# Pacing the loads of a decode loop by its tiles, in a hybrid decoder layer on eight cores

## The chip, the cores and the metric

The kernel runs on the eight cores of one Trainium2 chip, one program on each core. The time of a run is that of its slowest core, in microseconds (us) on the device. Every core has the same engines: PE (matmuls), DVE, ACT and POOL (vector, scalar and general work), and SP, which here only starts transfers. Each engine works through its own list of instructions in order; engines wait for each other by counting semaphores. A DMA that is issued from SP or POOL is moved by 16 DMA engines that all of a core's transfers share.

## The reference

One layer of a decoder for a prompt of 1024 tokens and for eight further sequences of one token each, which have 8192 earlier tokens in a paged cache. Cut to what matters here:

```python
def mla_queries(c_q, pos, g_q_a, w_uq, g_qn):
    q = (rms_norm(c_q, g_q_a) @ w_uq).reshape(...)          # 8 heads of 64 + 32
    q = concat([q[..., :64], apply_rope(q[..., 64:], ...)])
    return rms_norm(q, qk_gain(g_qn))

def mla_keys(ckv, kpe, w_uk, g_kn):
    k_nope = einsum('btc,chd->bthd', ckv, w_uk)
    return rms_norm(concat([k_nope, broadcast(kpe)]), qk_gain(g_kn))

h = rms_norm(x)
u, c_q, ckv, kpe = split(h @ w_in)            # 512, 384, 256, 32 columns
pool = causal trailing means of u over 2, 4, 8, 16 positions, minus u
decode: s = q . mla_keys(cache and new row); softmax; the latents summed by it; w_uv
prompt: causal attention over 1024 tokens with the same keys and queries
x1 = x + concat(norm(pool map), norm(attention)) @ w_o
y  = x1 + w_down(silu(conv3(gate)) * up)
```

## The kernel before, in words

Each core owns 128 prompt rows and one decode sequence. Its program has these stages.

1. **Own rows.** `own_part(n)` (L608) multiplies the core's rows by block n of `w_own`, eight matmuls each. Blocks 0 to 2 make the query latent `cq`; blocks 3 to 6 are the pooled columns. Five blocks (`EARLY`) have their place from the start, two come late. SP starts all weights in one list (L375 to L394). PE does parts 0 to 4, and DVE scales parts 3 and 4 into `uT` (`keep_own`, L1286).
2. **Queries.** 24 matmuls with `w_uq` (L635), a small sum for the decode query (L639), then the decode query folded through `w_ukT` (L715). In between PE transposes the first two cache tiles (L678 to L680).
3. **The decode loop.** 64 tiles of 128 cache rows and one tile for the new row. For tile t: PE transposes it (`turn`), ACT rounds it to a high part (`c_high`, L1066), DVE takes the low part (`c_low`, L1330 and L1331), and PE forms the keys and the raw scores from both (`keys`, L688, twelve matmuls), the last of which adds one to the semaphore `keyed`. So `keyed` is the number of tiles whose keys are done. ACT squares the keys (L1087) and copies the scores (L1088); DVE sums the squares (L1347).
4. **Work inside the loop.** At fixed tiles each engine does pieces of other stages: the late own parts, the query norm, the new row, squares of the prompt's rows (`token_squares`, L1092, on ACT from tile 34 on, one every third tile). For the query norm POOL squares all queries (`q_sq`, L476), and DVE, at its tile 7 and ahead of `c_low(8)`, waits for that (`q_squared`) before it rotates the queries in place (L1392).
5. After tile 64 come the prompt's latents, keys, attention, `w_o` and the feed-forward part.

The cache comes by eight gathers of eight tiles each, issued by POOL, each in two halves: `cache_a` (L460, the first four tiles and the rotary columns of all eight) and `cache_b` (L461, the other four). POOL does its other work between them, in the order of its program. The gathers share two semaphores, one for even and one for odd chunks, and `GATHERED` holds the count that says that a chunk has landed.

Before the change, chunk 0 is fetched when `w_uq` has landed, chunk 1 when the late own weights have landed, chunk 2 when `w_lat` has landed, all ahead of `q_sq`; chunks 3 to 5 follow the pool sums and the scaling of `w_lat`, and 6 and 7 follow the last product of the query chain. SP starts the late own weights, then `w_lat` and the seven constants, at once behind each other; then two blocks each of `x_nat` and `xT` when the queries are ready, and each further `x_nat` when ACT has squared the one two before it (L401). POOL stores two pooling states (`pool_own` and `pool_s`, L510 and L511) behind the products `dT` (L507, L508).

Of the kernel before, what the change touches and what calls it, by code (L numbers as in the profile page):

```python
# [41 lines left out]
QC = RQ // P  # L42
# [25 lines left out]
CHUNKS = PAST // CHUNK  # L68
# [11 lines left out]
OWN_ORDER = tuple(range(NG, OC)) + tuple(range(NG))  # L80
EARLY = QC + 2

GATHERED = ((0, 16), (1, 32), (0, 48), (1, 64), (0, 112), (0, 112), (1, 128), (1, 128))

FIRST = PER // 2 * RK + PER * DR


Q_SUMS_AT, NEW_AT, TOKENS_AT, HALO_AT, ROTARY_AT = 8, 22, 34, 44, 38

W_SPLIT_AT, X_SPLIT_AT, X_BUFS = 30, 58, 4  # L90
PT_BUFS = 4
# [72 lines left out]
def build(nc, io, stack):  # L164
# [196 lines left out]
    @block.sync  # L361
    def _(sp):
        sp.dma_start(xo[:, 0:DC // 2], io["xo"][:, 0:DC // 2]).then_inc(s["xo_in"], 16)
        sp.dma_start(xo[:, DC // 2:], io["xo"][:, DC // 2:]).then_inc(s["xo_rest_in"], 16)
        sp.dma_start(cols[:], io["cols"]).then_inc(s["cols_in"], 16)
        sp.dma_start(pages[:], io["pages"]).then_inc(own_in[0], 16)
        def own_weights(n):
            c = OWN_ORDER[n]
            if n == 0:

                half = DC * P // 2
                sp.dma_start(own_weight(n)[:, 0:half], io["w_own"][c][:, 0:half]).then_inc(s["first_in"], 16)
                sp.dma_start(own_weight(n)[:, half:], io["w_own"][c][:, half:]).then_inc(own_in[n], 16)
            else:
                sp.dma_start(own_weight(n), io["w_own"][c]).then_inc(own_in[min(n, EARLY)], 16)  # L375

        for n in range(EARLY):
            own_weights(n)
        for dst, name in ((q_rope[DN:P], "q_rope"), (w_uq[:], "w_uq")):
            sp.dma_start(dst, io[name]).then_inc(s["uq_in"], 16)  # L380
        for dst, name in ((ident[:], "ident"), (w_ukT[:], "w_ukT"), (w_uk[:], "w_uk")):
            sp.dma_start(dst, io[name]).then_inc(s["uk_in"], 16)

        sp.wait_ge(*gathered(0))
# [12 lines left out]
        sp.wait_ge(s["q_ready"], 1)
        for i in range(PT):
            if i >= 2:
                sp.wait_ge(s["xn_squared"], i - 1)  # L400
            sp.dma_start(x_nat[:, i % 2, :], io["x_nat"][i]).then_inc(x_nat_in[i % 2], 16)  # L401
            if i < 2:
                sp.dma_start(xT[i][:], io["xT"][i]).then_inc(xT_in[i], 16)
        for i in range(2, PT):
            if i == 2:

                sp.wait_ge(s["scored"], TILES // BATCH + 1)
            if i >= X_BUFS:
                sp.wait_ge(s["lat_done"], i - X_BUFS + 1)
            sp.dma_start(xT[i % X_BUFS][:], io["xT"][i]).then_inc(xT_in[i % X_BUFS], 16)  # L410

        sp.wait_ge(s["ctx_done"], 1)
        sp.dma_start(kT[DH:DH + 1, :, :], io["mask_row"]).then_inc(s["consts_in"], 16)

        sp.wait_ge(s["v_done"], PT)
        for d in range(DC):
            sp.dma_start(w_out(d), io["w_o"][d]).then_inc(w_o_in[d // 4], 16)


        for n in range(FC + DC * DOWN_PARTS):  # L420
# [20 lines left out]

    @block.gpsimd
    def _(pool):
# [10 lines left out]
        pool.wait_ge(s["cleared"], 4)  # L454


        def gather(*chunks, landed=None):
            for c in chunks:
                at = bass.IndirectOffsetOnAxis(ap=index[:, c:c + 1], axis=0)
                nc.gpsimd.indirect_dma_start(cache[:, c, 0:FIRST], None, io["cache_a"], at).then_inc(gathered(c)[0], 16)  # L460
                nc.gpsimd.indirect_dma_start(cache[:, c, FIRST:], None, io["cache_b"], at).then_inc(landed or gathered(c)[0], 16)  # L461

        pool.wait_ge(s["index_set"], 1)
        pool.wait_ge(s["uq_in"], 32)
        gather(0, landed=slot_in[2])
        pool.wait_ge(own_in[EARLY], 16 * (OC - EARLY))
        gather(1)
        pool.wait_ge(s["lat_w_in"], 16)
        pool.wait_ge(*gathered(0))
        gather(2)  # L470

        pool.wait_ge(s["q_kept"], len(GROUPS))
        pool.wait_ge(s["q_swapped"], len(GROUPS))
# [10 lines left out]
        step(nc.gpsimd.tensor_tensor(sum8[:, :, 7:W], sum4[:, 1:3, 7:W], sum4[:, 1:3, 3:W - 4], ALU.add))  # L484
        step(nc.gpsimd.tensor_tensor(sum16[:, 15:W], sum8[:, 1, 15:W], sum8[:, 1, 7:W - 8], ALU.add))

        nc.gpsimd.tensor_tensor(w_lat[:], w_lat[:], many("g_mix").unsqueeze(2).to_broadcast([P, DC, LAT]), ALU.mult)\
            .then_inc(s["w_lat_scaled"], 1)
        pool.wait_ge(*gathered(1))
        gather(3)  # L490
        pool.wait_ge(*gathered(2))
        gather(4, 5)
# [6 lines left out]
        step(nc.gpsimd.tensor_scalar(q_root[:], q_root[:], gqk[:], 1.0, ALU.mult, ALU.mult))  # L499
        pool.wait_ge(s["q_spun"], 2)  # L500
        nc.gpsimd.tensor_tensor(qT[0:DH], q_raw[:], q_root[:], ALU.mult).then_inc(s["q_ready"], 1)
        pool.wait_ge(*gathered(3))
        gather(6, 7)
        pool.wait_ge(s["q_ready"], 1)
        pool.wait_ge(s["consts_in"], 16 * CONSTS)
        for g, src in enumerate((sum2[:, 0, PRE:W], sum4[:, 0, PRE:W], sum8[:, 0, PRE:W], sum16[:, PRE:W])):
            step(nc.gpsimd.tensor_tensor(dT[:, g, 0:HALO + P], src, counts[:, g, :], ALU.mult))  # L507
        nc.gpsimd.tensor_tensor(dT[:, :, 0:HALO + P], dT[:, :, 0:HALO + P], uT[:, :, PRE:W], ALU.subtract).then_inc(s["sums_made"], 1)  # L508

        pool.dma_start(io["pool_own"], uT[:, :, W - HIST:W]).then_inc(s["states_stored"], 16)  # L510
        pool.dma_start(io["pool_s"], usT[:, :, 1:HIST + 1]).then_inc(s["states_stored"], 16)  # L511

# [2 lines left out]
        nc.gpsimd.tensor_tensor(w_lat_lo[:], w_lat[:], w_lat_hi[:].bitcast(F32), ALU.subtract).then_inc(s["x_lo_set"], 1)  # L515

        for c in range(CHUNKS + 1):
            if c >= 2:
                pool.wait_ge(s["kpe_summed"], c - 1)
            if c < CHUNKS:  # L520
                pool.wait_ge(*gathered(c))
                src = cache[:, c, rotary_at:FIRST].rearrange("p (k n) -> p k n", n=DR)
                nc.gpsimd.tensor_tensor(kpe_sq[:, c % 2], src, src, ALU.mult).then_inc(s["kpe_squared"], 1)
            else:
                pool.wait_ge(s["new_set"], 1)
                src = new_lat[:, RK:LAT]
                nc.gpsimd.tensor_tensor(kpe_sq[:, c % 2, 0, :], src, src, ALU.mult).then_inc(s["kpe_squared"], 1)
# [68 lines left out]
    def _(pe):  # L596
# [663 lines left out]
    def _(dve):  # L1260
# [35 lines left out]
        for k in range(QC):  # L1296
            last = stt(out=cqn[:, k, :], in0=cq[:, k, :], scalar=col("g_q_a", k), in1=cq_stat[2][:], op0=ALU.mult, op1=ALU.mult)
        last.then_inc(s["cq_normed"], 1)
        for n in range(QC, EARLY):
            dve.wait_ge(s["own_done"], n + 1)  # L1300
            keep_own(n)

        dve.wait_ge(s["uq_in"], 32)
        for g, (h0, n) in enumerate(GROUPS):
# [403 lines left out]
```

## Time and profile before

| | us |
|---|---|
| time, median of 3 runs | 412.51 (411.99 to 412.7) |
| the profiled execution's own time | 413.11 |
| its span on the slowest core (core 6) | 411.3 |
| spans of cores 0 to 7 | 410.2, 409.4, 400.3, 402.9, 404.2, 406.7, 411.3, 411.0 |
| PE busy on core 6 | 389.8 (95% of the span) |
| DVE, ACT, POOL busy | 235.9, 164.5, 109.8 |
| moved by DMA on core 6 | 68.20 MB, 166 GB/s over the span |

All rows are of this one execution. A row of the timeline has the start, the duration, the engine, the line, the operation, the destination and its sources, and in brackets how long the engine had been idle before it and what released it. Matmuls with f32 operands take two passes each, so x48 in a row is 24 matmuls. A row of windows has the stretch, its length, then the busy time and in brackets the instructions of PE, of its weight loads, of DVE, ACT and POOL, then the clock that TensorE was granted as a share of 2.4 GHz (0.50 is 1.2 GHz), the busy share of the 16 DMA engines, and GB/s.

### The profile page before, as it was taken

The page shows a single profiled execution, that of the slowest core. Times are in us where ns is not written, and L with a number is a line of the kernel's source. Part 1 is how long each engine was busy: PE and PEld are TensorE (multiplying, and loading weights), DVE is VectorE, ACT ScalarE, POOL GpSimd, SP SyncE. Part 2 cuts the span into 40 slices and gives each one's busy share as a digit, 9 for nine tenths or more (in the row PEclk, how much of TensorE's full clock was granted, in tenths as well). Part 3 has the DMA queues.
Part 4 walks back from the last instruction along what each step waited for, and adds up shares of the span by engine and source line. Part 5 has one row for each costly group of instructions (what it writes and reads, how often), then busy time and mean ns, then how long its engine had stood idle before and what let it go on. Part 6 is the DMA issues. An engine that isn't in the chain of part 4 may idle for free.

```text
span 411.3 us, 8356 instructions; the slowest of 8 cores (400.3 to 411.3 us)
## 1 busy us (share of the span) xinstructions
PE 389.8 (95%) x3250; PEld 363.0 (88%) x3250; DVE 235.9 (57%) x597; ACT 164.5 (40%) x451; POOL 109.8 (27%) x131
## 2 busy tenths in 40 slices
PE   5968998999989999999999898999999999999996
PEld 5867997998989999998698455699999999999995
DVE  2314484655857766669875246525688888881000
ACT  3113365656857776675357354342211111110000
POOL 2021295297421132465512033312011101110000
PEclk9986999999999999999999999999999999999999
DMA  8949916308953200730000019969899998669900
GB/s 211 323 169 241 333 67 218 128 2 240 214 129 104 67 2 0 187 124 0 21 0 2 0 44 281 349 217 296 261 289 291 296 291 241 194 201 267 300 17 19
DMA packets 16282, 68.20 MB, mean 166 GB/s; under 512 B 2145, under 2 KB 3921, under 8 KB 13169
## 3 DMA queue, kind: packets, MB, share of 16 engines
q1 hardware_dynamic: 13762, 58.01, 48.6%
q0 software_dynamic: 2480, 9.65, 7.5%
q8 instruction: 26, 0.43, 0.4%
q14 instruction: 14, 0.11, 0.1%
HBM read 66.87 MB, written 0.78 MB: 164 GB/s over the span
## 4 chain that ended last, share of the span: by engine, by line
PE 83%; issue 6%; ACT 3%; DMA 2%; DVE 2%; POOL 2%; SPq 1%; POOLq 0%; ACTq 0%; DVEq 0%
PE banks L688 21%; PE banks L969 10%; PE banks L1003 10%; PE banks L977 10%; PE banks L889 4%; PE banks L834 3%; PE banks L608 2%; DMA w_own<-in_w_own 2%; PE banks L758 2%; PE banks L759 2%; PE banks L848 2%; PE banks L762 2%; PE banks L789 2%; PE banks L635 2%; PE banks L680 2%
## 5 line engine op out<-in xcount | busy, mean ns | idle before, releaser
L688 PE MATMUL banks<-wk_hi,c_hi 128*128 128x260 f32 x260 | 58.5, 307 | 3.8 <-ACT d_raw L1088 2.2
L688 PE MATMUL banks<-wk_hi,c_lo 128*128 128x260 f32 x260 | 52.9, 285 | 0.0
L688 PE MATMUL banks<-wk_lo,c_hi 128*128 128x260 f32 x260 | 52.8, 285 | 0.0
L1347 DVE TENSOR_REDUCE d_ss<-sq_d 128x8 f32<-128x512 f32 x65 | 44.3, 682 | 4.0 <-ACT sq_d L1087 1.8
L688 PEld LDWEIGHTS banks<-wk_hi,c_hi 128*128 128x128 f32 x260 | 40.1, 191 | 5.7 <-ACT d_raw L1088 3.6
L1331 DVE TENSOR_TENSOR c_lo<-banks,c_hi 128x256 fp32r<-128x256 f32 x65 | 27.2, 420 | 29.7 <-ACT c_hi L1066 26.2
L969 PE MATMUL banks<-h2T,ring 128*128 128x131 f32 x352 | 43.4, 275 | 0.4 <-DVE x1T L1536 0.4
L977 PE MATMUL banks<-h2T,ring 128*128 128x129 f32 x352 | 42.9, 275 | 0.0
L969 PEld LDWEIGHTS banks<-h2T,ring 128*128 128x128 f32 x352 | 41.4, 190 | 0.6 <-DVE x1T L1536 0.6
L977 PEld LDWEIGHTS banks<-h2T,ring 128*128 128x128 f32 x352 | 41.0, 191 | 0.0
L688 PEld LDWEIGHTS banks<-wk_lo,c_hi 128*128 128x128 f32 x260 | 40.7, 191 | 0.0
L688 PEld LDWEIGHTS banks<-wk_hi,c_lo 128*128 128x128 f32 x260 | 40.5, 190 | 0.0
L1087 ACT ACTIVATE sq_d<-banks 128x512 f32<-128x512 f32 x65 | 39.0, 600 | 1.9 <-PE banks L688 1.9
L1003 PE MATMUL banks<-gT,ring 128*128 128x129 f32 x352 | 39.5, 274 | 0.0
L1003 PEld LDWEIGHTS banks<-gT,ring 128*128 128x128 f32 x352 | 39.4, 191 | 0.0
L1066 ACT ACTIVATE c_hi<-banks 128x256 fp32r<-128x256 f32 x65 | 24.8, 383 | 35.1 <-PE banks L680 35.1
L1256 ACT ACTIVATE sig<-acc 128x129 f32<-128x129 f32 x22 | 6.9, 312 | 62.7 <-DVE acc L1559 62.7
L589 POOL TENSOR_TENSOR normed<-acc,ffn_root 128x129 f32<-128x129 f32 x22 | 9.1, 412 | 73.2 <-DVE acc L1559 73.2
L532 POOL TENSOR_TENSOR x_lo<-xT,x_hi 128x1024 fp32r<-128x1024 f32 x8 | 19.4, 2426 | 21.2 <-ACT x_hi L1106 21.1
L1578 DVE TENSOR_TENSOR x1T<-x1T,banks 128x129 f32<-128x129 f32 x8 | 2.3, 290 | 34.4 <-PE banks L1003 34.4
L1565 DVE RECIPROCAL sig<-sig 128x129 f32<-128x129 f32 x22 | 21.1, 958 | 0.0
L563 POOL TENSOR_SCALAR probs<-probs,inv 128x1024 f32<-128x1024 f32 x9 | 10.1, 1118 | 32.6 <-DVE inv L1506 32.6
(321 smaller groups left out, 774.0 us busy)
## 6 DMA issues: line engine op xcount, KB each, us to landing
ring<-in_w_gu SPq DMA_DIRECT2D x22, 1024.0 KB, 7.0
ring<-in_w_down SPq DMA_DIRECT2D x16, 704.0 KB, 6.0
x_nat<-in_x_nat SPq DMA_DIRECT2D x8, 512.0 KB, 6.0
xT<-in_xT SPq DMA_DIRECT2D x8, 512.0 KB, 4.9
w_o<-in_w_o SPq DMA_DIRECT2D x7, 512.0 KB, 9.0
w_own<-in_w_own SPq DMA_DIRECT2D x4, 512.0 KB, 9.9
w_uq<-in_w_uq SPq DMA_DIRECT2D x1, 1536.0 KB, 16.2
w_lat<-in_w_lat SPq DMA_DIRECT2D x1, 1152.0 KB
```

The lines of the kernel that those rows point to most:

```text
L532: nc.gpsimd.tensor_tensor(x_lo[i % X_BUFS][:], xT[i % X_BUFS][:], x_hi[:, i % 2].bitcast(F32), ALU.subtract).then_inc(s["x_lo_set"], 1)
L688: last = nc.tensor.matmul(keys_of(t)[:, a, 0:SCORED], x[:, t % 3, ck, :], w[:, ck, a, :], start=(n == 0), stop=(n == len(terms) - 1))
L834: last = nc.tensor.matmul(out, x[:, ck, tile], w[:, ck, half, 0:NH // 2 * DN], start=(n == 0), stop=(n == last_term))
L889: last = nc.tensor.matmul(bank(O_BANK[d % O_BANKS])[:, 0:T], w_out(d)[:, k * P:(k + 1) * P], mixT[:, k, :], start=(k == 0), stop=(k == DC ...
L969: last = nc.tensor.matmul(bank(GATE_BANK(f))[:, 0:T], w[:, 0, k, :], h2T[:, k, :], start=(k == 0), stop=(k == DC - 1))
L977: last = nc.tensor.matmul(bank(UP_BANK(f))[:, 0:YW], w[:, 1, k, :], h2T[:, k, HALO:T], start=(k == 0), stop=(k == DC - 1))
L1003: last = nc.tensor.matmul(bank(6 + d % 2)[:, 0:YW], ring[:, n % RING, j * P:(j + 1) * P], gT[:, f, :], start=(f == 0), stop=(f == FC - 1))
L1066: run(c_hi[:, t % 3], bank(t % 2)[:, 0:2 * P].rearrange("p (c n) -> p c n", c=2), copy).then_inc(s["hi_done"], 1)
L1087: run(sq_d[:, t % 2, :].rearrange("p (a n) -> p a n", a=2), keys_of(t)[:, :, 0:SCORED - NH // 2], square).then_inc(s["squared"], 1)
L1331: tt(c_lo[:, t % 3], bank(t % 2)[:, 0:2 * P].rearrange("p (c n) -> p c n", c=2), c_hi[:, t % 3].bitcast(F32), ALU.subtract)\
L1347: vec.tensor_reduce(d_ss[:, t, :], sq_d[:, t % 2, :].rearrange("p (h d) -> p h d", d=DN), AX.X, ALU.add).then_inc(s["summed"], 1)
L1565: step(vec.reciprocal(z, z))
```

## The change

- **Own part 4.** Its weights are started by SP behind `w_uk`, no longer ahead of `w_uq`. PE does it after the small sum of the decode query, no longer ahead of the queries. DVE's `keep_own(4)` goes behind the low part of `w_uk`.
- **Paced loads on SP.** `w_lat` is started when `keyed` is 3, `g_kv` and `k_rope` at 9, `counts` and `w_pool` at 14, the two masks at 20, `w_uv` at 26. The loads of `x_nat` and `xT` stand behind these in SP's list.
- **Paced gathers on POOL.** From chunk 1 on each half has a tile to wait for, and chunk c also waits for chunk c-2 to have landed. Halves a and b are released at `keyed` 1 (b only) for chunk 1, then 5 and 7, 10 and 12, 16 and 18, 24 and 26, 28 and 30, 40 and 42. Chunk 2 still stands ahead of `q_sq`, chunk 6 stands ahead of the two stores, chunk 7 inside the loop of the rotary squares.
- DVE's sums of the rotary squares begin at tile 40, no longer at 38.

```diff
-GATHERED = ((0, 16), (1, 32), (0, 48), (1, 64), (0, 112), (0, 112), (1, 128), (1, 128))
+GATHERED = tuple((c % 2, 16 * (c // 2 * 2 + (1, 2)[c % 2])) for c in range(CHUNKS))
-Q_SUMS_AT, NEW_AT, TOKENS_AT, HALO_AT, ROTARY_AT = 8, 22, 34, 44, 38
+Q_SUMS_AT, NEW_AT, TOKENS_AT, HALO_AT, ROTARY_AT = 8, 22, 34, 44, 40
...
-        for n in range(EARLY):
+        for n in range(QC + 1):
             own_weights(n)
         for dst, name in ((q_rope[DN:P], "q_rope"), (w_uq[:], "w_uq")):
             sp.dma_start(dst, io[name]).then_inc(s["uq_in"], 16)
         for dst, name in ((ident[:], "ident"), (w_ukT[:], "w_ukT"), (w_uk[:], "w_uk")):
             sp.dma_start(dst, io[name]).then_inc(s["uk_in"], 16)
+        own_weights(QC + 1)
...
+        sp.wait_ge(s["keyed"], 3)
         sp.dma_start(w_lat[:], io["w_lat"]).then_inc(s["lat_w_in"], 16)
+        sp.wait_ge(s["keyed"], 9)
...
+        sp.wait_ge(s["keyed"], 26)
         sp.dma_start(w_uv[:], io["w_uv"]).then_inc(s["consts_in"], 16)
...
+        def gather(c, paces=(None, None)):
+            at = bass.IndirectOffsetOnAxis(ap=index[:, c:c + 1], axis=0)
+            if c >= 2:
+                pool.wait_ge(*gathered(c - 2))
+            if paces[0]:
+                pool.wait_ge(s["keyed"], paces[0])
+            nc.gpsimd.indirect_dma_start(cache[:, c, 0:FIRST], None, io["cache_a"], at).then_inc(gathered(c)[0], 16)
+            if paces[1]:
+                pool.wait_ge(s["keyed"], paces[1])
+            nc.gpsimd.indirect_dma_start(cache[:, c, FIRST:], None, io["cache_b"], at).then_inc(gathered(c)[0] if c else slot_in[2], 16)
...
         pool.wait_ge(own_in[EARLY], 16 * (OC - EARLY))
-        gather(1)
-        pool.wait_ge(s["lat_w_in"], 16)
-        pool.wait_ge(*gathered(0))
-        gather(2)
+        gather(1, (None, 1))
+        gather(2, (5, 7))
...
         last.then_inc(s["cq_summed"], 1)
         own_part(3, range(DC // 2, DC))
-        own_part(4)
...
         nc.tensor.matmul(bank(7)[0:DH, 0:NH], ones[0:DH, 0:DH], dec_sq[:], start=True, stop=True).then_inc(s["dec_done"], 1)
+        own_part(4)
...
         tt(wk_lo[:, :, :, cols_w], by_half(w_uk[:]), wk_hi[:, :, :, cols_w].bitcast(F32), ALU.subtract)
+        dve.wait_ge(s["own_done"], EARLY)
+        keep_own(QC + 1)
```

In the program's order, with the semaphores that a row waits for in brackets:

POOL around chunk 2 and the squares of the queries, before (`slot_in0` and `slot_in1` count landed chunks, `own_in5` the late own weights):

```order
L460 DMA cache_125<-in_cache_a,index_74 128x1280 [waits own_in5]
L461 DMA cache_125<-in_cache_b,index_74 128x1024
L460 DMA cache_125<-in_cache_a,index_74 128x1280 [waits slot_in0,lat_w_in]
L461 DMA cache_125<-in_cache_b,index_74 128x1024
L476 ISA
L476 TENSOR_TENSOR q_sq_136<-q_raw_134 96x1048 [waits own_kept,dec_ready,q_swapped,q_kept]
```

and of the change:

```order
L473 DMA cache_125<-in_cache_a,index_74 128x1280 [waits own_in5]
L476 DMA cache_125<-in_cache_b,index_74 128x1024 [waits keyed]
L473 DMA cache_125<-in_cache_a,index_74 128x1280 [waits keyed,slot_in0]
L476 DMA cache_125<-in_cache_b,index_74 128x1024 [waits keyed]
L489 ISA
L489 TENSOR_TENSOR q_sq_136<-q_raw_134 96x1048 [waits own_kept,dec_ready,q_swapped,q_kept]
```

The place of `q_sq` in POOL's list is the same; three of the gathers ahead of it now wait for a count of tiles, the last of them for 7.

PE from the queries to the first transposes, of the change (`dec_sq` is the decode query's squares, `own_in4` the weights of part 4):

```order
L648 MATMUL banks<-cqn_142,w_uq_147 128x131 [waits own_kept,uq_in,cq_normed]
L648 MATMUL banks<-cqn_142,w_uq_147 128x131 x23
L652 MATMUL banks<-dec_sq_79,ones_50 96x8 [waits own_squared]
L622 MATMUL banks<-hT_135,w_own_174 128x147 [waits own_in4]
L622 MATMUL banks<-hT_135,w_own_174 128x147 x7
L692 MATMUL banks<-ident_49,cache_125 128x128 [waits q_swapped,slot_in0,q_kept,uk_in]
```

The eight matmuls of part 4 stood directly ahead of the first of these rows before, at L608; now they stand between the sum and the first transpose.

## Rows read from the trace of the kernel before

**Rows 1.** Span and mean granted clock of two cores.

```profile
core 0: 410.2 us, clock 0.979
core 6: 411.3 us, clock 0.988
```

**Rows 2.** Windows of core 6: the decode loop and the rest; columns as told above.

```profile
37.50:165.00 127.50, 123.74 (x1011) 119.69 (x1012) 79.48 (x184) 79.78 (x246) 56.10 (x48) 0.99 0.46 128
165.00:411.30 246.30, 238.47 (x2065) 217.36 (x2065) 144.33 (x368) 76.10 (x184) 49.36 (x71) 1.00 0.59 175
```

**Rows 3.** Timeline of PE on core 6, from the own parts to the first keys.

```profile
17.36 3.16 PE L608 MATMUL banks<-hT,w_own 128*128 128x147 f32 x24
23.56 7.03 PE L635 MATMUL banks<-cqn,w_uq 128*128 128x131 f32 x48 [3.05 <-issue]
30.85 0.34 PE L639 MATMUL banks<-dec_sq,ones 96*96 96x8 f32 x2 [0.26 <-ACT dec_sq L1033]
...
33.32 3.58 PE L715 MATMUL banks<-q_dec,w_ukT 128*128 128x2 f32 x16 [1.26 <-DVE q_pe L1317]
```

**Rows 4.** Timeline of DVE on core 6, around 20 us.

```profile
19.49 0.89 DVE L1297 SCALAR_TENSOR_TENSOR cqn<-cq,cols,cq_root 128x131 f32<-128x131 f32 x3
```

**Rows 5.** Windows of core 6, 5 us each.

```profile
15.00:20.00 5.00, 5.00 (x42) 4.83 (x41) 1.89 (x7) 1.22 (x3) 0.00 (x0) 1.00 0.97 324
30.00:35.00 5.00, 3.35 (x21) 2.86 (x20) 3.65 (x13) 2.70 (x9) 0.00 (x0) 0.83 0.75 202
35.00:40.00 5.00, 4.92 (x22) 4.52 (x23) 1.05 (x5) 1.21 (x5) 1.87 (x2) 0.50 1.00 277
70.00:75.00 5.00, 3.98 (x31) 3.74 (x32) 3.15 (x7) 3.73 (x13) 0.00 (x0) 1.00 0.97 374
```

**Rows 6.** Timeline of POOL on core 6: second half of chunk 2, squares of the queries.

```profile
42.74 0.94 POOL L461 DMA_INDIRECT cache<-in_cache_b,index  x1 [0.30 <-issue]
50.48 1.93 POOL L476 TENSOR_TENSOR q_sq<-q_raw 96x1048 f32<-96x1048 f32 x1 [6.80 <-DVE uT L1286]
```

**Rows 7.** Timeline of DVE on core 6, tiles 7 and 8.

```profile
53.41 1.64 DVE L1392 TENSOR_TENSOR q_raw<-q_raw,q_rope 32x1048 f32<-32x1048 f32 x1
...
55.29 0.42 DVE L1331 TENSOR_TENSOR c_lo<-banks,c_hi 128x256 fp32r<-128x256 f32 x1
```

**Rows 8.** Timeline of PE on core 6: last keys of tile 6, first keys of tiles 8, 12, 16.

```profile
54.55 0.41 PE L688 MATMUL banks<-wk_hi,c_lo 128*128 128x260 f32 x2
...
56.61 0.48 PE L688 MATMUL banks<-wk_hi,c_hi 128*128 128x260 f32 x2
...
64.58 0.49 PE L688 MATMUL banks<-wk_hi,c_hi 128*128 128x260 f32 x2
...
70.48 0.51 PE L688 MATMUL banks<-wk_hi,c_hi 128*128 128x260 f32 x2 [1.34 <-issue]
...
74.66 0.49 PE L688 MATMUL banks<-wk_hi,c_hi 128*128 128x260 f32 x2
```

**Rows 9.** Windows of core 0: tiles 6 to 18, and behind its wait at tile 40.

```profile
50.00:80.00 30.00, 29.87 (x241) 28.55 (x240) 20.98 (x41) 19.34 (x61) 19.42 (x16) 1.00 0.40 121
120.00:125.00 5.00, 5.00 (x31) 5.00 (x31) 2.20 (x5) 2.28 (x8) 0.61 (x1) 0.66 0.29 97
```

**Rows 10.** Timeline of core 0 around tile 40: SP, POOL, ACT and PE.

```profile
105.30 19.09 SPq L401 DMA_DIRECT2D x_nat<-in_x_nat  x4
...
98.37 0.83 POOL L511 DMA_DIRECT2D out_pool_s<-usT  x1
...
117.22 1.06 ACT L1092 ACTIVATE x_nat<-x_nat 128x1024 f32<-128x1024 f32 x1 [2.21 <-DMA x_nat<-in_x_nat]
...
119.25 0.51 PE L688 MATMUL banks<-wk_hi,c_hi 128*128 128x260 f32 x2 [2.06 <-ACT d_raw L1088]
```

**Rows 11.** DMA issues of core 0, 0 to 130 us: destination, KB each, median us to landing.

```profile
x_nat<-in_x_nat SPq DMA_DIRECT2D x6, 512.0 KB, 6.3
out_pool_s<-usT POOLq DMA_DIRECT2D x1, 30.0 KB, 15.2
```

More of the change, by code:

```diff
@@ L386, in _ @@
             own_weights(n)
+        sp.wait_ge(s["keyed"], 3)
         sp.dma_start(w_lat[:], io["w_lat"]).then_inc(s["lat_w_in"], 16)
+        sp.wait_ge(s["keyed"], 9)
         sp.dma_start(g_kv[:], bass.AP(io["g_kv"].tensor, io["g_kv"].offset, [[0, P], [1, RK]])).then_inc(s["consts_in"], 16)
         sp.dma_start(k_rope[:], io["k_rope"]).then_inc(s["consts_in"], 16)
+        sp.wait_ge(s["keyed"], 14)
         sp.dma_start(counts[:], io["counts"]).then_inc(s["consts_in"], 16)
         sp.dma_start(w_pool[:], io["w_pool"]).then_inc(s["consts_in"], 16)
+        sp.wait_ge(s["keyed"], 20)
         sp.dma_start(causal[:], io["causal"]).then_inc(s["consts_in"], 16)
         sp.dma_start(halo_mask[:], io["halo_mask"]).then_inc(s["consts_in"], 16)
+        sp.wait_ge(s["keyed"], 26)
         sp.dma_start(w_uv[:], io["w_uv"]).then_inc(s["consts_in"], 16)
@@ L454, in _ @@
         pool.wait_ge(s["cleared"], 4)
[L457 to L461, printed above, removed]
+        def gather(c, paces=(None, None)):
[8 more added lines that the diff above has]
+            nc.gpsimd.indirect_dma_start(cache[:, c, FIRST:], None, io["cache_b"], at).then_inc(gathered(c)[0] if c else slot_in[2], 16)
         pool.wait_ge(s["index_set"], 1)
         pool.wait_ge(s["uq_in"], 32)
-        gather(0, landed=slot_in[2])
+        gather(0)
         pool.wait_ge(own_in[EARLY], 16 * (OC - EARLY))
-        gather(1)
-        pool.wait_ge(s["lat_w_in"], 16)
-        pool.wait_ge(*gathered(0))
-        gather(2)
+        gather(1, (None, 1))
+        gather(2, (5, 7))
         pool.wait_ge(s["q_kept"], len(GROUPS))
@@ L485, in _ @@
         step(nc.gpsimd.tensor_tensor(sum16[:, 15:W], sum8[:, 1, 15:W], sum8[:, 1, 7:W - 8], ALU.add))
+        gather(3, (10, 12))
+        pool.wait_ge(s["lat_w_in"], 16)
         nc.gpsimd.tensor_tensor(w_lat[:], w_lat[:], many("g_mix").unsqueeze(2).to_broadcast([P, DC, LAT]), ALU.mult)\
             .then_inc(s["w_lat_scaled"], 1)
[L489 to L492, printed above, removed]
+        gather(4, (16, 18))
         pool.wait_ge(s["q_guessed"], len(GROUPS))
@@ L501, in _ @@
         nc.gpsimd.tensor_tensor(qT[0:DH], q_raw[:], q_root[:], ALU.mult).then_inc(s["q_ready"], 1)
-        pool.wait_ge(*gathered(3))
-        gather(6, 7)
+        gather(5, (24, 26))
         pool.wait_ge(s["q_ready"], 1)
@@ L517, in _ @@
         for c in range(CHUNKS + 1):
+            if c == 2:
+                gather(7, (40, 42))
             if c >= 2:
@@ L1298, in _ @@
         last.then_inc(s["cq_normed"], 1)
-        for n in range(QC, EARLY):
-            dve.wait_ge(s["own_done"], n + 1)
-            keep_own(n)
+        dve.wait_ge(s["own_done"], QC + 1)
+        keep_own(QC)
         dve.wait_ge(s["uq_in"], 32)
```

1 line of the change is left out of this document (added).

## The prediction

> **What bounds the kernel now.** I read the spans of the cores first. The time is that of the slowest core: core 6, with core 0 only 1.1 us behind it [rows 1]. A gain on core 6 alone is worth that much at most; a loss on all cores counts whole. Then the windows: PE is busy for 123.74 of the 127.5 us of the decode loop and 238.47 of the 246.3 behind it, at full clock [rows 2]. So PE bounds both, and time comes or goes only where PE waits or is granted half its clock. The change ends with tile 42, so nothing behind the loop moves but by what the loop ends earlier or later. Last I followed PE through the start and the loop for idle time: ahead of the queries and of the folded decode query [rows 3], behind tile 12 on core 6 [rows 8], at tile 40 [rows 10].
>
> **The change part by part**, made first for core 6.
>
> *The weights of part 4 behind `w_uq`.* PE waited 3.05 us before the queries at 23.56 [rows 3]. `w_uq` has 512 KB less ahead of it, at the 324 GB/s of that stretch [rows 5] 1.6 us. The other input, `cqn`, is whole at 20.38 [rows 4], 3.2 us ahead, so it does not take over. **-1.6**; bounds 0 (the 16 DMA engines serve all queued loads together) and -3.05.
>
> *Part 4 between the sum and the first transposes.* 24 passes of this product took 3.16 [rows 3], so its 16 passes take 2.1. PE idled 1.26 before the folded query [rows 3]; that wait is on DVE's chain behind the sum and takes in some transposes which can follow it. Part 4 thus covers the wait and pushes what follows by some **+0.45**; bounds 0 and +0.84 (2.1 less 1.26). `keep_own(4)` goes ahead of the first `c_low`. It is smaller than the 128x256 subtraction, which took 0.42 [rows 7], and lies beside PE's 3.58 of folded query [rows 3]: nothing; without this cover 0.42.
>
> *The clock there.* From 30 to 35 the granted clock was 0.83 and from 35 to 40 0.50, which is 1.2 GHz [rows 5]: 0.17 and 0.50 of 5 us each, 3.35 us lost, after PE had idled before the queries and again before the folded query. With part 4 in the second gap PE works on; the first stays, shorter. I take **-2.0**, nearer to the whole loss than to none, as the low clock follows the second gap; bounds 0 and -3.35.
>
> *Chunk 2 ahead of `q_sq`.* This is the new wait. POOL issued that half at 42.74 and did `q_sq` from 50.48 to 52.41 [rows 6]. Now the half waits for `keyed` 7, the end of tile 6, 54.96 [rows 8]. Behind it come the issue (0.94) and `q_sq` (1.93) [rows 6]: 57.83 at the earliest. DVE waits for `q_sq` at its tile 7, and the product there and the low part of tile 8 behind it took from 53.41 to 55.71 [rows 7], 2.30: 60.13, with some 0.4 for the wakes of POOL, DVE and PE 60.5. PE began the keys of tile 8 at 56.61 [rows 8], and has nothing but transposes that doesn't need them. **+4.0** on every core; it needs no slow load, only the program's order. Bounds 3.5 (no time for wakes) and 4.5. Were PE at another place in its loop, the same difference would stand, as all of it counts from the end of tile 6.
>
> *The clock behind that wait.* At tile 40 core 0 idled 2.06 [rows 10] and was granted 0.66 in the next 5 us [rows 9]: 1.7 lost. Where core 6 idled 1.34 at 70.48 [rows 8] the clock stayed 1.00 [rows 5]. The new wait is longer than either: **+1.7**, bounds 0 and the 3.35 above.
>
> *Paced gathers and weights.* On core 6 tiles 8 to 12 took 7.97 us and tiles 12 to 16 10.08 [rows 8], while 374 GB/s were moved [rows 5]: chunks 3 to 5 were issued together, and PE waited. One half at a time, two tiles apart, and each some five tiles ahead of need, removes that: **-2.1** on core 6 (bounds 0, -2.1), 0 on core 0, which had 29.87 of 30 busy there [rows 9]. SP's waits hold back `x_nat` and `xT`, POOL's hold back the pool sums and the query chain. The end of that chain frees the first `x_nat` loads, which now follow `keyed` 26 and are needed at tile 34. Eight tiles at 1.96 (127.5 for 65, [rows 2]) are 15.7 us against 6.3 for one load [rows 11]: nothing, with that slack as its cover.
>
> *The third `x_nat` at tile 40.* ACT waited 2.21 for it, PE 2.06 behind ACT [rows 10], and 1.7 of clock followed: 3.8 on core 0. It was issued at 105.30, 6.9 us after the store of `pool_s` at 98.37 [rows 10], which took 15.2 to land [rows 11]. Now the stores stand behind chunk 6, whose second half waits for `keyed` 30, so they go out about three tiles and the issues before the load, some 4.5 us. Fewer gathers are under way then, but the stores are nearer. I take **0**; bounds -3.8 and, if the load slips by all the 2.4 us by which the stores move, +2.4. The Trainium skill, DMA: Bandwidth & Descriptors, Specifications, puts transfers below 512 B below line rate, since they are done as read-modify-write; the rows agree as far as 30 KB took 15.2 us and 512 KB 6.3 [rows 11]. By that rule the place of the stores would decide, not the bulk, and this term would be +2.4.
>
> **Sum.** Core 6: -1.6 +0.45 -2.0 +4.0 +1.7 -2.1 = +0.45, span 411.75. Core 0, whose start I take to gain as core 6's: -1.6 +0.45 -2.0 +4.0 +1.7 = +2.55, span 412.75. Core 0 becomes the slowest, 1.45 above 411.3. The profiled execution took 413.11, 1.8 above its span and 0.6 above the median; against the median of 412.51 the forecast is 412.51 + 1.45, **414.0 us**.
>
> **The rivals.**
> - *A: the wait at tile 40 goes (ends faster).* It decides where the load takes under 9.7 us: 11.9 from 105.30 to 117.22 less the 2.21 that ACT stood [rows 10]. For it: no pair of chunks is in flight beside the stores. Against: the stores come closer. Core 0 becomes -1.25; core 6, whose wait is of the same kind, about -1.2, so 411.3. The Trainium skill, the same page, Rules for kernel authors, says to issue a DMA early and wait late; this rival needs the later issue to win.
> - *B: the stores land on the load:* +2.4 on core 0, 416.4.
> - *C: the wait at tile 8 costs no clock.* PE has transposes in it, and on core 6 1.34 idle left the clock whole [rows 5, 8]. Core 0 +0.85, core 6 -1.25: 0.25 below 411.3, 412.3.
> - *D: A and C together:* core 0 -2.95, core 6 about as much: 409.6.
>
> That the change does not do what it says hardly can be: its waits stand in the order.
>
> **How the numbers follow.** The forecast 0.33, A 0.25, C 0.18, B 0.12, D 0.12. About 0.2%, 0.8 us, is what a measurement of this kernel can tell from no change. A and D are faster: 0.37. C is the same: 0.18. The forecast and B are slower: 0.45. The range goes from just below D to just above B, 409.3 to 416.8, which leaves out the ends of the bounds (a full gain of clock at the start with D, a lost -1.6 with B). The slower cases alone would have 413.2 to 416.8.
>
> **What would show it.** In the profile after: `q_sq` behind a wait of POOL for `keyed`, starting about 1 us after the end of tile 6; DVE's rotation behind it; PE idle for some 4 us ahead of the keys of tile 8 on every core, and a clock below 1.00 in the windows behind. PE starting the queries 1.6 us earlier against `cqn`, no idle before the folded query, and a clock above 0.83 and 0.50 there. Tiles 12 to 16 at 8 us on core 6. ACT waiting for `x_nat` at tile 40 as before on core 0. Wrong it would be if the idle time at tile 8 were under 3 us, if core 0 were not slower than before, or if the windows behind tile 8 stood at 1.00.

## The result, and the profile after

The changed kernel took 415.57 and 415.74 us in the two executions that can be compared; the median over all four is 421.17, since the other two ran with a lower clock on several cores of one die, which is left out below. Against the kernel before, 412.56 in the median, the ratio is 1.0098, with a 95% interval of 1.0054 to 1.0141: slower by 4 us by the ratio, by 3 us by the two times against that median. The forecast was 414.0, range 409.3 to 416.8.

The profiled execution is that of 415.57. Spans and clocks by core, cut to four:

```profile
core 0: 404.7 us, clock 0.996
core 1: 413.8 us, clock 0.979
...
core 3: 404.0 us, clock 0.996
core 4: 413.5 us, clock 0.979
```

The cores lie 10 us apart, the slowest 2.5 above the slowest of before, core 6 [rows 1]. Cores 0 and 6, for which the prediction did its sums, took 404.7 and 406.6 (410.6 and 410.8 in the other execution), so neither is the slowest. Cores 0 and 3 are the only two without a wait at tile 40. I follow core 1, the slowest, through the stretches of the prediction, and say where core 6 differs. First the timeline of PE at the start:

```profile
20.78 7.32 PE L648 MATMUL banks<-cqn,w_uq 128*128 128x131 f32 x48 [1.97 <-DVE cqn L1311]
...
28.55 2.25 PE L622 MATMUL banks<-hT,w_own 128*128 128x147 f32 x16
31.18 1.84 PE L729 MATMUL banks<-q_dec,w_ukT 128*128 128x2 f32 x16
33.64 0.50 PE L702 MATMUL banks<-wk_hi,c_hi 128*128 128x260 f32 x2 [0.30 <-DVE q_rot L1358]
```

Part 4 now lies between the queries and the folded query, and the 1.26 us of idle time ahead of that [rows 3] are gone. The queries wait for `cqn`, no longer for their weights. The folded query took 1.84 where core 6 took 3.58 at the low clock before. The windows of core 1, with the columns of [rows 2], then two of core 6:

```profile
20.00:25.00 5.00, 4.22 (x22) 4.22 (x23) 1.11 (x5) 0.23 (x2) 2.16 (x2) 0.66 0.93 299
25.00:30.00 5.00, 4.74 (x41) 4.55 (x40) 2.22 (x8) 2.56 (x8) 0.00 (x0) 1.00 0.62 186
30.00:35.00 5.00, 4.70 (x40) 4.46 (x39) 3.53 (x12) 2.28 (x10) 0.94 (x1) 0.97 0.47 166
35.00:40.00 5.00, 5.00 (x33) 5.00 (x33) 1.58 (x5) 1.85 (x6) 0.94 (x1) 0.69 0.82 172
...
55.00:60.00 5.00, 3.21 (x16) 3.24 (x16) 4.91 (x9) 0.94 (x3) 4.76 (x4) 0.52 0.06 25
60.00:65.00 5.00, 5.00 (x33) 4.20 (x32) 1.59 (x3) 2.75 (x9) 1.05 (x3) 0.80 0.28 59
```

```profile
50.00:55.00 5.00, 1.77 (x13) 1.80 (x14) 3.73 (x6) 0.94 (x3) 4.84 (x5) 0.95 0.27 95
55.00:60.00 5.00, 5.00 (x29) 4.20 (x29) 3.03 (x6) 2.37 (x7) 1.83 (x3) 0.71 0.21 59
```

From 30 to 40 the clock cost core 1 0.03 and 0.31 of 5 us, 1.7, against 3.35 on core 6 before [rows 5]. From 55 to 65 it cost 0.48 and 0.20 of 5 us, 3.4, where before there was nothing. Core 6 itself was at 1.00 from 20 to 50 and lost 0.05 and 0.29 of 5 us behind tile 8, 1.7. By the same count five cores (0, 3, 5, 6 and 7) lost nothing at the start and 1.7 behind tile 8; cores 1, 2 and 4, the three slowest, lost 3.4 at each. What stands ahead of the loss at tile 8, on POOL, DVE and PE of core 1, and last a row of PE on core 6 before:

```profile
51.72 0.94 POOL L476 DMA_INDIRECT cache<-in_cache_b,index  x1 [2.17 <-PE banks L702]
52.77 1.94 POOL L489 TENSOR_TENSOR q_sq<-q_raw 96x1048 f32<-96x1048 f32 x1
...
54.74 1.25 DVE L1407 TENSOR_TENSOR q_raw<-q_raw,q_rope 32x1048 f32<-32x1048 f32 x1 [4.87 <-POOL q_sq L489]
...
52.71 0.40 PE L702 MATMUL banks<-wk_hi,c_lo 128*128 128x260 f32 x2
56.79 0.45 PE L693 MATMUL banks<-ident,cache 128*128 128x128 f32 x1 [3.68 <-DVE c_lo L1346]
...
57.11 0.78 PE L702 MATMUL banks<-wk_hi,c_hi 128*128 128x260 f32 x2
...
61.82 0.57 PE L702 MATMUL banks<-wk_hi,c_hi 128*128 128x260 f32 x2
```

```profile
59.12 0.49 PE L688 MATMUL banks<-wk_hi,c_hi 128*128 128x260 f32 x2
```

These rows are the chain that was forecast. POOL waits for PE, issues the half, squares the queries; DVE stood 4.87 us for that; PE ended the keys of tile 7 at 53.11 and began those of tile 8 at 57.11, 4.0 later, at half clock (0.78 for a first pair that took 0.48 in [rows 8]). Of the 4.0, 3.68 are idle time and the rest two transposes. All eight cores show this idle time of 3.68. From the first keys of tile 8 to those of tile 9 core 1 then took 4.71 (57.11 to 61.82), where core 6 before took 2.51 (56.61 in [rows 8] to 59.12): the low clock cost 2.2 there.

Tile 40 on core 1: SP, POOL, ACT and PE, then two windows and the DMA issues:

```profile
108.00 21.45 SPq L409 DMA_DIRECT2D x_nat<-in_x_nat  x4
...
107.37 0.90 POOL L523 DMA_DIRECT2D out_pool_s<-usT  x1
...
121.43 1.06 ACT L1106 ACTIVATE x_nat<-x_nat 128x1024 f32<-128x1024 f32 x1 [3.73 <-DMA x_nat<-in_x_nat]
...
123.45 0.80 PE L702 MATMUL banks<-wk_hi,c_hi 128*128 128x260 f32 x2 [3.56 <-ACT d_raw L1102]
```

```profile
120.00:125.00 5.00, 1.55 (x7) 1.55 (x8) 2.04 (x4) 2.80 (x8) 1.05 (x1) 0.84 0.75 169
125.00:130.00 5.00, 5.00 (x37) 5.00 (x37) 1.87 (x5) 2.88 (x9) 1.19 (x2) 0.82 0.35 132
```

```profile
out_pool_own<-uT POOLq DMA_DIRECT2D x1, 30.0 KB, 12.0
out_pool_s<-usT POOLq DMA_DIRECT2D x1, 30.0 KB, 13.4
```

The stores go out 0.6 us ahead of the third `x_nat`, not 6.9 as in [rows 10], and the load takes 13.4 us until ACT starts, not 11.9. ACT waits 2.3 to 4.7 us on six cores; before, it was 1.7 to 2.8 on four. Behind it, on core 1, the clock cost another 0.16 and 0.18 of 5 us, 1.7.

### The profile page after: what moved, and what is told of

It reads as the page before. It is cut to its first block, busy times and chain, and to the rows that moved or that the text cites. A ratio compares the mean times of both kernels' runs of the same rounds, so it can differ in the third digit from the quotient of the medians.

```text
span 413.8 us, 8361 instructions; the slowest of 8 cores (404.0 to 413.8 us)
## 1 busy us (share of the span) xinstructions
PE 391.9 (95%) x3250; PEld 365.6 (88%) x3250; DVE 235.6 (57%) x597; ACT 164.6 (40%) x451; POOL 110.7 (27%) x131
## 4 chain that ended last, share of the span: by engine, by line
PE 80%; issue 6%; DMA 5%; ACT 3%; POOL 3%; DVE 1%; SPq 1%; POOLq 0%; ACTq 0%; DVEq 0%
PE banks L702 19%; PE banks L983 10%; PE banks L1017 10%; PE banks L991 9%; PE banks L903 4%; DMA x_nat<-in_x_nat 3%; PE banks L848 3%; PE banks L622 3%; PE banks L772 2%; PE banks L773 2%; PE banks L862 2%; DMA w_own<-in_w_own 2%; PE banks L776 2%; PE banks L803 2%; PE banks L648 2%
## 5 line engine op out<-in xcount | busy, mean ns | idle before, releaser
L702 PE MATMUL banks<-wk_hi,c_hi 128*128 128x260 f32 x260 | 59.5, 311 | 4.0 <-ACT d_raw L1102 3.6
L702 PE MATMUL banks<-wk_hi,c_lo 128*128 128x260 f32 x260 | 53.9, 290 | 0.0
L702 PEld LDWEIGHTS banks<-wk_hi,c_hi 128*128 128x128 f32 x260 | 41.2, 196 | 5.1 <-ACT d_raw L1102 4.4
L702 PEld LDWEIGHTS banks<-wk_hi,c_lo 128*128 128x128 f32 x260 | 41.4, 194 | 0.0
L473 POOL DMA_INDIRECT cache<-in_cache_a,index x8 | 8.1, 1014 | 53.9 <-PE banks L702 24.9
L693 PE MATMUL banks<-ident,cache 128*128 128x128 f32 x64 | 18.9, 296 | 3.7 <-DVE c_lo L1346 3.7
```

The lines of the kernel that those rows point to most:

```text
L693: nc.tensor.transpose(out[:, 0:P], src[:, 0:P], ident[:])
L702: last = nc.tensor.matmul(keys_of(t)[:, a, 0:SCORED], x[:, t % 3, ck, :], w[:, ck, a, :], start=(n == 0), stop=(n == len(terms) - 1))
```

## The experiments

Each was timed against the kernel before on the same chip. The first four separate the two waits and the start. The squares of the queries ahead of chunk 2:

```diff
-        gather(2, (5, 7))
...
         nc.gpsimd.tensor_tensor(q_sq[:], q_raw[:], q_raw[:], ALU.mult).then_inc(s["q_squared"], 1)
+        gather(2, (5, 7))
```

> The changed kernel with one thing moved: POOL squares the queries ahead of the two halves of chunk 2, whose waits for 5 and 7 tiles stay. Theory (the wait at tile 8 is the order of POOL's list, and it costs the 4.0 us idle ahead of tile 8 and a low clock behind it): no idle time of PE over 1 us at tile 8 on any core, tiles 8 and 9 together back from some 10.5 us on core 1 to 4.2 as before, the time 4 to 6 us below that of the changed kernel (415.7), so 409.5 to 411.5. Rival (DVE is late at tile 7 for another reason, such as the late own parts): the idle time at tile 8 stays over 3 us and the time within 1 us of 415.7. The wait at tile 40 stays in either case.

Measured: 408.25 against 411.79, ratio 0.9897 (0.9828 to 0.9967). POOL and PE of core 6, and ACT at tile 40:

```profile
46.86 1.93 POOL L488 TENSOR_TENSOR q_sq<-q_raw 96x1048 f32<-96x1048 f32 x1 [9.98 <-DVE uT L1300]
...
53.00 0.48 PE L702 MATMUL banks<-wk_hi,c_hi 128*128 128x260 f32 x2
...
117.50 1.06 ACT L1106 ACTIVATE x_nat<-x_nat 128x1024 f32<-128x1024 f32 x1 [6.15 <-DMA x_nat<-in_x_nat]
```

The wait at tile 8 is gone on all cores, and the clock's loss with it: the order of POOL's list was its cause. The time lies below the expected 409.5 to 411.5. The wait at tile 40 stays, up to 6.15 us.

The two stores behind the rotary squares:

```diff
-        pool.dma_start(io["pool_own"], uT[:, :, W - HIST:W]).then_inc(s["states_stored"], 16)
-        pool.dma_start(io["pool_s"], usT[:, :, 1:HIST + 1]).then_inc(s["states_stored"], 16)
...
+        pool.dma_start(io["pool_own"], uT[:, :, W - HIST:W]).then_inc(s["states_stored"], 16)
+        pool.dma_start(io["pool_s"], usT[:, :, 1:HIST + 1]).then_inc(s["states_stored"], 16)
         pool.dma_start(io["lat_s"], new_lat[0:1, :]).then_inc(s["states_stored"], 16)
```

> The changed kernel with the two stores of the pooling states moved behind the loop of rotary squares, ahead of the store of the new latent. Theory B (the stores' small pieces delay the third load of x_nat): ACT's wait for x_nat at tile 40 (3.7 us on cores 1, 2 and 4, 4.7 on core 7) goes on every core, the load takes under 9 us, the slowest core gains 5 to 7 us, so 409 to 411. Rival (the gathers and the other loads of x_nat and xT are what it waits behind): the wait stays over 2 us on at least three cores, time within 1.5 us of 415.7. The wait at tile 8 stays in either case.

Each store is 512 runs of 15 values, 60 bytes, by the code. Measured: ratio 0.9947 (0.991 to 0.9985), times 409.22 to 410.23. DVE of core 0 at tile 8, and ACT there for the third `x_nat`:

```profile
53.54 1.25 DVE L1407 TENSOR_TENSOR q_raw<-q_raw,q_rope 32x1048 f32<-32x1048 f32 x1 [4.88 <-POOL q_sq L489]
...
116.39 1.08 ACT L1106 ACTIVATE x_nat<-x_nat 128x1024 f32<-128x1024 f32 x1
```

The second row has no wait in front, and none of the eight cores has one; the gathers and the other loads are all still there. So the wait at tile 40 comes from the stores.

Part 4 in its old place (its lines of the change's diff taken back):

> The changed kernel with own part 4, its weights and its scaling back in their old places; gathers and weights paced as in the change. Theory (the move of part 4 is what shortened the start: 1.6 by the weights, 2.0 by the clock, less 0.45): the keys of tile 2 end about 3 us later than in the changed kernel on most cores (cores 0, 3, 6 and 7 at 36 to 37 us there, before at 40 to 44), time 2 to 3.5 us above 415.7. Rival (the start is shorter since the held-back w_lat and constants leave the DMA engines to chunk 0): the end of tile 2 within 1 us of the changed kernel's.

Measured: 418.77, ratio 1.0136 (1.0057 to 1.0215), 3.1 above 415.7; the interval overlaps that of the changed kernel, so the time alone does not show it. The traces do: on the mean of the cores the keys of tile 2 end at 41.1, against 38.1 in the changed kernel and 40.8 before. PE of core 0:

```profile
31.84 3.30 PE L728 MATMUL banks<-q_dec,w_ukT 128*128 128x2 f32 x16 [1.26 <-DVE q_pe L1330]
```

The idle time of 1.26 and the slow folded query are back, with pacing in place. The shorter start is the move of part 4.

Both edits, squares first and stores late:

> Both edits together: the squares of the queries ahead of chunk 2, and the two state stores behind the rotary squares. Theory: neither the idle time at tile 8 nor the wait at tile 40 is left, spans of all cores within some 4 us of each other at 399 to 404, time 401 to 406, faster than both kernels. Rival (one wait hides the other, the load of x_nat would be late again as the loop comes to it 5 us sooner): a wait of over 2 us at tile 40 on some core, time 408 or more.

Measured: 403.32, ratio 0.9773 (0.9706 to 0.984), 8.5 below the kernel before; no core has a wait of PE over 0.8 us in the loop. The spans:

```profile
core 0: 403.1 us, clock 0.992
core 1: 400.2 us, clock 0.996
core 2: 397.4 us, clock 1.000
```

The next four ask what the pieces are worth without pacing, and how much of the stores it takes. The kernel before with the same edit of the stores:

> The kernel before with one thing moved: the two state stores go behind the loop of rotary squares. Theory (the stores delayed the third x_nat already before the change): ACT's wait for x_nat at tile 40, 1.7 to 2.8 us on cores 0, 1, 6 and 7, goes; spans of those four cores fall by 2 to 4 us, the time by about 2 to 4 to 408 to 410. Rival (before the change it was chunks 6 and 7, issued together just ahead): the waits stay, time within 1 us of before.

Measured: 410.47 against 411.18, ratio 0.9984 (0.9956 to 1.0013). ACT's wait for `x_nat` is gone on every core, yet the time can't be told from no change. Cores 4 to 7 are the slowest, with waits of PE at tile 6, 9 or 14 (407.3 on core 4, with 1.81 at tile 6 and 1.76 at tile 9), and waits of this kind stand in the kernel before too (core 5 idled 3.51 at 51.08, core 7 3.06 at 68.48). The mechanism was right, the gain was not: the waits of cores 4 to 7 hold the time where it was.

That with part 4 moved too (as in the change, with its weights and its scaling), and then part 4 alone:

```diff
         own_part(3, range(DC // 2, DC))
-        own_part(4)
...
         nc.tensor.matmul(bank(7)[0:DH, 0:NH], ones[0:DH, 0:DH], dec_sq[:], start=True, stop=True).then_inc(s["dec_done"], 1)
+        own_part(4)
```

> The kernel before with own part 4, its weights and its scaling where the change puts them, and the two state stores behind the rotary squares; no load or gather waits for a tile. Theory (pacing is worth what the gathers of chunks 1 and 3 to 5 cost behind each other, 2 to 5 us on cores 4 to 7, and the rest of the run with both edits is these two moves): the waits ahead of tiles 6 and 12 to 15 stay on some cores, spans of cores 4 to 7 some 2 to 5 us above those of the run with both edits, time 405 to 408. Rival (pacing gives nothing that the later tiles don't give back): 403 to 404 as there.

> The kernel before with only own part 4, its weights and its scaling where the change puts them. Theory: the keys of tile 2 end some 3 us sooner than before on the mean of the cores, as in the changed kernel against the run with part 4 in its old place (38.1 against 41.1); the wait at tile 40 stays on some cores; time 408.5 to 411. Rival (the start is shorter only while chunk 1 and w_lat wait for tiles): end of tile 2 within 1 us of before, time 411.5 to 413.

Measured: ratios 0.9976 (0.9958 to 0.9994) and 0.9978 (0.995 to 1.0007); 409.85 and 410.28 against 411.18. PE at tile 6, core 7 of the first and core 6 of the second:

```profile
51.16 0.45 PE L679 MATMUL banks<-ident,cache 128*128 128x128 f32 x1 [4.52 <-issue]
```

```profile
50.83 0.45 PE L679 MATMUL banks<-ident,cache 128*128 128x128 f32 x1 [3.89 <-issue]
```

Both rows are transposes of tile 8, the first of chunk 1, which PE does ahead of the keys of tile 6; in the code it waits there for that chunk to have landed, which the profile shows only as "issue". Five cores have this wait in the first run and seven in the second, of 1.2 to 4.52 us. So without pacing the loop comes to chunk 1 sooner than its data, and most of the start's gain is given back there. The first time lies 1.9 above what I expected at most, the second within it. In the second run the wait at tile 40 was not there, against the expectation, except for 0.23 on core 4; why the stores did not tell there stays open.

The run with both edits, but only `pool_s` late:

```diff
         pool.dma_start(io["pool_own"], uT[:, :, W - HIST:W]).then_inc(s["states_stored"], 16)
-        pool.dma_start(io["pool_s"], usT[:, :, 1:HIST + 1]).then_inc(s["states_stored"], 16)
...
+        pool.dma_start(io["pool_s"], usT[:, :, 1:HIST + 1]).then_inc(s["states_stored"], 16)
         pool.dma_start(io["lat_s"], new_lat[0:1, :]).then_inc(s["states_stored"], 16)
```

> The run with both edits, but only pool_s goes behind the rotary squares; pool_own stays behind chunk 6. It is half of the small pieces. Theory (the wait grows with the pieces that the load of x_nat has to share the DMA engines with): a wait at tile 40 on fewer cores and shorter than with both stores there (up to 6.3 us, on six cores), under 2.5 us; time 404 to 406.5. Rival (any store behind chunk 6 holds the load up as much, for instance by what it does to the queue): waits of 3 us and more on several cores, time 407 or more.

Measured: 403.59, just below the 404 to 406.5 expected, ratio 0.9836 (0.9793 to 0.9878). Two cores wait, the longer:

```profile
109.12 1.06 ACT L1106 ACTIVATE x_nat<-x_nat 128x1024 f32<-128x1024 f32 x1 [1.09 <-DMA x_nat<-in_x_nat]
```

Half of the pieces cost nearly nothing, both together up to 6.15 (the run with the squares first): the wait grows faster than the pieces.

The next three part the pacing of SP from that of POOL, and try another place for the stores. First all five waits of SP for `keyed` taken out, then all waits of the gathers for it, each from the run with both edits:

```diff
-        sp.wait_ge(s["keyed"], 3)
...
-        sp.wait_ge(s["keyed"], 9)
...
-        sp.wait_ge(s["keyed"], 14)
...
-        sp.wait_ge(s["keyed"], 20)
...
-        sp.wait_ge(s["keyed"], 26)
```

> The run with both edits, but SP waits for no tile: w_lat and the constants are started at once behind the late own weights, the gathers stay paced. Theory (what made PE wait at tile 6 for chunk 1 was w_lat and the constants in the DMA engines beside it): waits of 1 to 5 us at tile 6 on several cores, as in the run without any pacing, no wait at tiles 12 to 15; spans up by 1 to 5 us, time 405 to 408. Rival (the halves of chunk 2 beside chunk 1 made it wait): no wait at tile 6, time 403 to 404.

```diff
-            if paces[0]:
-                pool.wait_ge(s["keyed"], paces[0])
-            if paces[1]:
-                pool.wait_ge(s["keyed"], paces[1])
```

> The run with both edits, but no gather waits for a tile (chunk c still waits for chunk c-2 to have landed), SP's loads stay paced. Theory as above: no wait over 1 us at tile 6, since chunk 1 has the DMA engines to itself and chunk 2 stands behind the squares of the queries; the later chunks come sooner and nobody waits for them; time 403 to 405. Rival (it is the pacing of the gathers that takes away the waits ahead of tiles 6 and 12 to 15): waits there of 1 to 5 us on some cores, time 405 to 408.

Measured: 406.31, ratio 0.9863 (0.9823 to 0.9903), and 403.71, ratio 0.9789 (0.9748 to 0.983). PE of core 0 in the first:

```profile
48.38 0.30 PE L687 MATMUL banks<-ident,cache 128*128 128x128 f32 x1 [2.78 <-issue]
```

Six cores wait at tile 6 there, by 0.55 to 2.78; in the second none does, nor at tiles 12 to 15. So the useful part of the pacing is that `w_lat` and the constants keep out of the way of the cache until the loop runs. It is the waits at tile 6 that show this; the interval of the time just overlaps that of the run with both edits (0.9706 to 0.984). The waits of the gathers for a tile, which brought the wait at tile 8, give nothing that can be measured. Neither run has the waits at tiles 12 to 15, so which part took those away stays open; both keep the wait of each chunk for the one two before it. The Trainium skill, DMA: Bandwidth & Descriptors, Issuing engines are not separate DMA queues, says that transfers interleave on the same 16 engines whichever engine issued them; loads of SP that delay gathers of POOL by up to 2.78 us agree.

The run with squares first, and the stores ahead of chunk 6:

```diff
+        pool.dma_start(io["pool_own"], uT[:, :, W - HIST:W]).then_inc(s["states_stored"], 16)
+        pool.dma_start(io["pool_s"], usT[:, :, 1:HIST + 1]).then_inc(s["states_stored"], 16)
         gather(6, (28, 30))
-        pool.dma_start(io["pool_own"], uT[:, :, W - HIST:W]).then_inc(s["states_stored"], 16)
-        pool.dma_start(io["pool_s"], usT[:, :, 1:HIST + 1]).then_inc(s["states_stored"], 16)
```

> The run with the squares of the queries ahead of chunk 2, and the two stores directly behind the products dT, ahead of chunk 6 and not behind it; so they go out four tiles sooner, some 8 us. Theory (the wait at tile 40 goes with how near ahead of the third x_nat the stores are): waits at tile 40 under 2.5 us, on fewer than the seven cores that had up to 6.2; time 404 to 407 against 408.3. Rival (the place does not matter, as the pieces still share the DMA engines with the x_nat and xT ahead): waits as with the stores behind chunk 6, up to 6 us, time 407.5 to 409.

Measured: 408.44 and 409.32. Seven cores wait at tile 40, core 1 longest:

```profile
114.57 1.06 ACT L1106 ACTIVATE x_nat<-x_nat 128x1024 f32<-128x1024 f32 x1 [5.40 <-DMA x_nat<-in_x_nat]
```

My theory of the distance did not hold over the 3.5 us that the edit gave: on core 1 the stores went out at 95.00 and 95.73, 3.7 us ahead of the load at 99.47, where with the squares first alone they were 0.15 ahead, and the wait there was 5.40 against 1.36. The edit was to give 8 us, but `dT` waits for `w_uv`; a longer lead was not tried. What the load meets is in the windows of core 1, 3 us each, of this run and then of the one with both edits:

```profile
99.00:102.00 3.00, 3.00 (x28) 3.00 (x27) 2.40 (x8) 2.16 (x8) 2.69 (x2) 1.00 0.76 49
102.00:105.00 3.00, 3.00 (x28) 3.00 (x27) 2.02 (x4) 2.45 (x9) 3.00 (x2) 1.00 0.61 121
105.00:108.00 3.00, 3.00 (x29) 3.00 (x28) 2.22 (x4) 1.52 (x6) 0.76 (x2) 1.00 1.09 142
```

```profile
99.00:102.00 3.00, 3.00 (x28) 3.00 (x27) 2.51 (x9) 2.28 (x8) 2.47 (x2) 1.00 0.79 256
102.00:105.00 3.00, 3.00 (x28) 3.00 (x27) 2.16 (x5) 2.46 (x8) 3.00 (x2) 1.00 0.80 293
105.00:108.00 3.00, 3.00 (x29) 3.00 (x28) 2.20 (x4) 1.64 (x6) 0.90 (x2) 1.00 0.53 179
```

In the first 6 us the DMA engines are nearly as busy with the stores as without, but move 49 and 121 GB/s in place of 256 and 293; in the next 3 us they move 142 at a share of 1.09, where without the stores most of the work is done (0.53).

Last, both edits with part 4 in its old place:

> The run with both edits, but own part 4, its weights and its scaling back in their old places; loads and gathers stay paced. Theory (the move of part 4 is worth its 3 us in full once nothing behind it gives them back; before the change alone it was given back at tile 6): the keys of tile 2 end at 41 us on the mean of the cores, not at 38, no wait over 1 us at tiles 6, 8, 12 to 15 or 40, time some 3 us above the 403.3 of that run, 405.5 to 407.5. Rival (the later start is made up, as loads that the loop waits for are further ahead): 403 to 404.5.

Measured: 407.17 in one execution, 3.9 above the run with part 4 moved and within what was expected, but without an interval. The keys of tile 2 end at 40.6 on the mean of the cores, at 38.2 with part 4 moved. PE of core 1 has no wait at tiles 6, 8 or 40 and starts like the kernel before:

```profile
29.20 2.79 PE L728 MATMUL banks<-q_dec,w_ukT 128*128 128x2 f32 x16 [0.90 <-DVE q_pe L1330]
```

## Why the prediction was right, and where it was off

The direction and the main mechanism were right, and the time lies in the range; the kernel is slower by some 3 to 4 us where 1.45 was forecast, so the sizes were off. That the time lies in the range is in part luck. The sums by core missed: core 0, forecast 412.75 and the slowest, came to 404.7, as it lost its wait at tile 40 (rival A on that core) and had the full clock from 20 to 45, where windows of 0.65, 0.67, 1.00, 0.51 and 0.81 before make 6.8 us, not the 2.0 taken; core 6, forecast 411.75, came to 406.6. Core 1 set the time with 413.8, 4.4 above its 409.4 of before, by the terms below. By steps:

- **Wait at tile 8**, forecast +4.0: 4.0 on core 1 (53.11 to 57.11; before, the next keys followed at once). Shown by taking it away with the order of POOL's list alone.
- **Clock behind it**, forecast +1.7: 1.7 on five cores by the windows as I had counted them, but 3.4 on core 1, at the end of my bounds (3.35). The windows take in idle time: counted over PE's busy time it is 3.21 by 0.48 and 5.00 by 0.20, 2.5 us, near the 2.2 of the keys of tile 8. So on the core that set the time the term was undersized.
- **Third `x_nat` at tile 40**, forecast 0, upper bound +2.4: this is the step that failed. I weighed fewer gathers against nearer stores and let them cancel. The wait of PE is 3.56 on core 1, 1.5 more than core 0's 2.06 before [rows 10] and 0.9 more than core 1's own 2.63, with some 1.7 of clock behind each; cores 2 and 4, which had none before, wait 3.32 and 3.47, and it came on six cores, not four. That is the mechanism of rival B, which I gave 0.12, though core 0, for which B was reckoned, has no wait. The runs without the stores show that the wait is theirs. The stores being near is not enough for it: on core 0 the second went out at 103.14 and the load at 103.52, and ACT did not wait. The Trainium skill, DMA: Bandwidth & Descriptors, Specifications, has transfers below 512 B done as read-modify-write, below line rate; the runs agree in that the small pieces cost far more than their 60 KB, and no row shows how a single piece is written. The trace of before had the sign of it, in windows of core 6 that I left out of the argument:

```profile
105.00:110.00 5.00, 5.00 (x45) 5.00 (x44) 4.43 (x17) 3.74 (x13) 1.85 (x1) 1.00 0.94 177
110.00:115.00 5.00, 5.00 (x45) 5.00 (x44) 3.51 (x8) 3.73 (x13) 4.46 (x3) 1.00 1.25 144
```

  The engines were busy throughout and moved about half of the 324 GB/s of the start [rows 5].
- **Start**, forecast -1.6 by the weights and -2.0 by the clock, less 0.45: the queries begin on `cqn` and not on their weights, at 20.37 on core 6 (before 23.56) and at 20.78 on core 1 (before 22.09). I had said that `cqn` would not take over; it did, as the weights came sooner than reckoned: 3.2 gained on core 6, the end of my bounds, and 1.3 on core 1. The clock's loss from 20 to 45 fell by 1.7 on core 1, from 5.1 to 3.4, and by all of its 5.1 on core 6. The sum held on the mean of the cores, where part 4's move brings the keys of tile 2 3.0 sooner (38.1 against 41.1), forecast 3.15; by core its terms did not.
- **Pacing**, forecast -2.1 on core 6 and 0 on core 0. The waits at tiles 12 to 15 went as forecast. But I had not seen its larger worth: without it the sooner loop meets a wait of up to 4.5 us at tile 6, and SP's part of it alone carries that.

What stays open: why both stores cost so much more than one, why they cost nothing on cores 0 and 3 of the changed kernel nor in the kernel before with part 4 alone, and why cores 1, 2 and 4 lost clock at the start when the others, with as long an idle time ahead of the queries (1.92 to 2.46), did not.

## What to carry to other kernels

A wait put into an engine's list holds back everything behind it: before pacing a transfer, read what stands behind it on the issuing queue and which engine waits for that. Here one product behind one half of a gather cost 4 us on every core and the clock after it. And do not count small-piece stores near a load that the loop waits for by their bytes: here 60 KB moved to a quiet stretch, with the squares moved ahead, turned a change that lost 1% into one that gains 2.3%.

## What the runs showed of the hardware

With two stores of 30 KB each under way the DMA engines of core 1 moved 49, 121 and 142 GB/s in three windows of 3 us at a busy share of 0.61 to 1.09 (the run with the stores ahead of chunk 6), where 256 and 293 were moved in the first two without them; in the changed kernel a 512 KB load behind them took 13.4 us. With one such store alone ACT waited at most 1.09. An idle time of PE of 3.68 us at tile 8 was followed by a granted clock of 0.52 and 0.80 in two windows on core 1, and of 0.95 and 0.71 on core 6; after 3.56 us at tile 40 it was 0.84 and 0.82 on core 1. In the kernel before, 3.51 us on core 5 was followed by 1.00 (window 50 to 55), and 2.06 us on core 0 by 0.66 [rows 9, 10]: in this case the length of the idle time alone did not tell what the clock would cost.
